# A two-layer encoder trunk on eight cores: the second layer's input and output projections as plain float32 matmuls on unsplit operands

## The chip, the cores and the metric

One Trainium2 chip, all eight of its cores, one program. Each core computes 128 of the 1,024 output rows and all that those rows need; the cores don't exchange anything. The time is device microseconds of the slowest core, in one launch. The kernel before takes 883.34 us (median of 2 runs, 882.71 to 883.96).

## The reference, cut to what matters

Two layers on x of 1024 x 1024 float32. The change touches only the `else` branch, the mixer of layer 1: the products with `o_w_in` (1024 x 1280) and with `o_w_out` (1024 x 1024).

```python
for layer in range(DEPTH):
    if layer % 2 == 0:
        ...                                   # latent + sparse attention, its own projections
    else:
        h = rms_norm(x, o_norm[i]) @ o_w_in[i]
        q, k, v = jnp.split(h, odd_points, axis=-1)
        x = x + swa_mixer(q, k, v, o_qnorm[i], o_knorm[i], o_sinks[i], pos) @ o_w_out[i]
    x = x + conv_ffn(x, f_norm[layer], f_w_up[layer], f_conv_w[layer], f_conv_b[layer], f_w_down[layer])
```

## The kernel before, in words

Phases run one after the other, each a block in which every engine has its own instruction list; a barrier of all engines stands between blocks. The order of work is the order in which each list is written, and semaphores hold it together. The phases that matter here are, in order: `conv_ffn` of layer 0; the input projection of the window mixer (names `window_in_...`); its attention (`window_att_...`); its output projection (`window_out_...`, function `out_projection`); `conv_ffn` of layer 1.

**Split products.** A float32 operand is kept as two float32r parts, hi (the rounded value) and lo (the rest). `split_matmuls` (L154 to L156) then makes three matmuls of one product: hi by hi, lo by hi, hi by lo. `paired_matmuls` (L162, L163) makes two, where both parts of the activations stand side by side in one moving operand. ScalarE writes the hi parts by a copy, VectorE or GpSimd the lo parts by a subtraction.

**Input projection.** 256 tokens in two blocks of 128. The weights come in four groups (`WINDOW_GROUPS`: 256, 512, 256, 256 columns) of eight 128-row chunks; tile 0 and 1 are group 0 for the two token blocks, tiles 2 and 3 group 1, and so on to tile 7. A tile is eight chunks accumulated in one PSUM bank: the stationary operand is a 128 x 128 piece of the activations, the moving one 256 or 512 columns of weights. The raw weights lie in 18 places of `stage`; six chunks of group 0 are loaded during the layer before. ScalarE writes `x_hi` (L2491) and `w_hi` (L282), VectorE `x_lo` (L2524) and part of `w_lo` (L289), GpSimd the rest of `w_lo`. Meanwhile ScalarE, VectorE and TensorE form the sums of squares of the tokens (`SquareSum`); the roots (`rstd`, POOL L226) are applied when a tile leaves PSUM. Each tile then goes through `Heads`: ScalarE squares (L379), VectorE scales and sums (L399, L402, L409), GpSimd takes the root (L418), VectorE multiplies (L462) and does the cosine part of the rotation (L474), GpSimd the sine part (L434, L436), VectorE adds them (L485).

**Output projection.** TensorE turns the mixed heads in four groups of transposes (L2071), ScalarE and VectorE write hi and lo of `mix`, and then eight products c = 0 to 7, each of eight matmul pairs with 128 x 128 weights stationary and 2 x 130 columns moving. Weight chunk c lies in one of four places of `stage`; chunks 0 to 3 are loaded during the attention, 4 to 7 in this phase, and behind them SP issues the first nine loads of layer 1's `conv_ffn` weights (`load_ahead`), four of which go into those same four places. VectorE adds each product to `xT` (two additions, one for each half of the pair) and sums squares.

**Layer 1's conv_ffn** already multiplies raw gate and up weights by unsplit activations (L2209), 130 columns moving.

## Time and profile before

The profiled execution took 882.96 us; the slowest core's span in it is 880.9 us (core 3; the others 872.4 to 880.1), and about 2.1 us lie around it.

| engine | busy us | share of the span | instructions |
|---|---|---|---|
| PE (TensorE matmul) | 744.9 | 85% | 5038 |
| PEld (weight load, overlaps PE) | 662.6 | 75% | 5038 |
| DVE (VectorE) | 608.3 | 69% | 1211 |
| ACT (ScalarE) | 473.9 | 54% | 973 |
| POOL (GpSimd) | 313.5 | 36% | 294 |

DMA moved 101.87 MB at a mean of 116 GB/s. A plain float32 matmul shows in the records as two matmuls and two weight loads: layer 1's gate and up products are 176 matmuls each in the program and 352 records each in the profile. Matmuls are pipelined, so the spacing of their starts tells their cost, and not the duration of one. Idle time in brackets at a row's end is that of the row's engine just before it, with what ended it.

### The profile page before, as it was taken

The page shows a single profiled execution, that of the slowest core. Times are in us where ns is not written, and L with a number is a line of the kernel's source. Part 1 is how long each engine was busy: PE and PEld are TensorE (multiplying, and loading weights), DVE is VectorE, ACT ScalarE, POOL GpSimd, SP SyncE. Part 2 cuts the span into 40 slices and gives each one's busy share as a digit, 9 for nine tenths or more (in the row PEclk, how much of TensorE's full clock was granted, in tenths as well). Part 3 has the DMA queues.
Part 4 walks back from the last instruction along what each step waited for, and adds up shares of the span by engine and source line. Part 5 has one row for each costly group of instructions (what it writes and reads, how often), then busy time and mean ns, then how long its engine had stood idle before and what let it go on. Part 6 is the DMA issues. An engine that isn't in the chain of part 4 may idle for free. (4 is left out here: it accounts for less than half of the span.)

```text
span 880.9 us, 14286 instructions; the slowest of 8 cores (872.4 to 880.9 us)
## 1 busy us (share of the span) xinstructions
PE 744.9 (85%) x5038; PEld 662.6 (75%) x5038; DVE 608.3 (69%) x1211; ACT 473.9 (54%) x973; POOL 313.5 (36%) x294
## 2 busy tenths in 40 slices
PE   3858977675798888998949999999979596699997
PEld 3858964453256667898949999999977596699997
DVE  4897789687979965442377667575658766567776
ACT  4764545464588984654335645555436274144442
POOL 0444374276100061600251232232327814534443
PEclk9988987798878769998969999999988886799999
DMA  8522500200000002001706645554115024499991
GB/s 230 200 48 55 157 20 0 77 0 11 0 1 1 0 1 79 18 1 47 264 25 239 211 161 204 174 185 168 38 42 171 20 77 141 175 327 338 327 323 66
DMA packets 36629, 101.87 MB, mean 116 GB/s; under 512 B 4800, under 2 KB 14672, under 8 KB 35792
## 3 DMA queue, kind: packets, MB, share of 16 engines
q1 hardware_dynamic: 36560, 100.98, 34.4%
q8 instruction: 40, 0.66, 0.3%
q14 instruction: 29, 0.24, 0.1%
HBM read 100.42 MB, written 0.52 MB: 115 GB/s over the span
## 5 line engine op out<-in xcount | busy, mean ns | idle before, releaser
L2319 POOL TENSOR_TENSOR ffn_down_lo<-stage,ffn_down_hi 128x1024 fp32r<-128x1024 f32 x44 | 106.7, 2425 | 189.0 <-ACT ffn_down_hi L2260 188.5
L2266 ACT ACTIVATE ffn_gate_acc<-ffn_gate_psum,cols 128x256 f32<-128x256 f32 (+1 forms) x44 | 22.5, 511 | 114.4 <-PE ffn_gate_psum L156 75.3
L2360 DVE TENSOR_TENSOR ffn_hidden_parts<-ffn_hidden,ffn_hidden_parts 128x256 fp32r<-128x256 f32 (+1 forms) x44 | 76.3, 1734 | 7.0 <-ACT ffn_hidden_parts L2279 7.0
L2330 DVE TENSOR_TENSOR ffn_gate_lo<-stage,ffn_gate_hi 128x1024 fp32r<-128x1024 f32 x22 | 26.9, 1223 | 53.5 <-ACT ffn_gate_hi L2260 53.5
L154 PE MATMUL ffn_gate_psum<-ffn_xn_hi,ffn_gate_hi 128*128 128x258 f32 x176 | 51.8, 294 | 3.9 <-DVE ffn_xn_lo L2347 3.8
L156 PE MATMUL ffn_gate_psum<-ffn_xn_hi,ffn_gate_lo 128*128 128x258 f32 x176 | 50.9, 289 | 0.0
L155 PE MATMUL ffn_gate_psum<-ffn_xn_lo,ffn_gate_hi 128*128 128x258 f32 x176 | 50.6, 288 | 0.0
L154 PE MATMUL ffn_up_psum<-ffn_xn_hi,ffn_up_hi 128*128 128x258 f32 x176 | 50.0, 284 | 0.0
L155 PE MATMUL ffn_up_psum<-ffn_xn_lo,ffn_up_hi 128*128 128x258 f32 x176 | 49.8, 283 | 0.0
L156 PE MATMUL ffn_up_psum<-ffn_xn_hi,ffn_up_lo 128*128 128x258 f32 x176 | 49.8, 283 | 0.0
L154 PE MATMUL ffn_y<-ffn_hidden_parts,ffn_down_hi 128*128 128x256 f32 x176 | 49.5, 281 | 0.0
L155 PE MATMUL ffn_y<-ffn_hidden_parts,ffn_down_hi 128*128 128x256 f32 x176 | 49.3, 280 | 0.0
L156 PE MATMUL ffn_y<-ffn_hidden_parts,ffn_down_lo 128*128 128x256 f32 x176 | 48.9, 278 | 0.0
L2209 PEld LDWEIGHTS ffn_gate_psum<-ffn_scaled_x,stage 128*128 128x128 f32 x352 | 44.1, 196 | 1.7
L2209 PE MATMUL ffn_gate_psum<-ffn_scaled_x,stage 128*128 128x130 f32 x352 | 44.4, 280 | 0.0
L2209 PE MATMUL ffn_up_psum<-ffn_scaled_x,stage 128*128 128x130 f32 x352 | 43.0, 275 | 0.0
L642 DVE CUSTOM_DVE_ANT_0 topk_att_p<-topk_att_scores,global_scores 128x896 f32<-128x896 f32 (+2 forms) x17 | 19.4, 1145 | 33.0 <-PE topk_att_scores L599 33.0
L2209 PEld LDWEIGHTS ffn_up_psum<-ffn_scaled_x,stage 128*128 128x128 f32 x352 | 41.1, 190 | 0.0
L2260 ACT ACTIVATE ffn_down_hi<-stage 128x1024 fp32r<-128x1024 f32 x38 | 40.0, 1052 | 0.0
L2266 ACT ACTIVATE ffn_up_acc<-ffn_up_psum,cols 128x256 f32<-128x256 f32 (+1 forms) x44 | 22.6, 513 | 31.2 <-PE ffn_up_psum L2209 24.0
L621 PE MATMUL latent_att_out<-latent_v,latent_att_pt 128*128 128x64 f32 (+1 forms) x252 | 38.5, 313 | 0.0
L599 PE MATMUL latent_att_scores<-latent_kT,latent_qT 96*128 96x512 f32 (+1 forms) x64 | 37.8, 724 | 0.0
(422 smaller groups left out, 2595.6 us busy)
## 6 DMA issues: line engine op xcount, KB each, us to landing
stage<-in_w_up SPq DMA_DIRECT2D x88, 512.0 KB, 6.4
stage<-in_w_down SPq DMA_DIRECT2D x44, 512.0 KB, 6.2
index_xk<-in_x_keys SPq DMA_DIRECT2D x4, 1024.0 KB, 8.3
global_causal<-in_w_in SPq DMA_DIRECT2D x32, 128.0 KB, 3.4
stage<-in_e_w_out SPq DMA_DIRECT2D x8, 512.0 KB, 5.0
stage<-in_o_w_out SPq DMA_DIRECT2D x8, 512.0 KB, 5.4
stage<-in_o_w_in SPq DMA_DIRECT2D x24, 128.0 KB, 3.1
stage<-in_o_w_in SPq DMA_DIRECT2D x8, 256.0 KB, 6.2
```

Source lines behind the costliest of these rows:

```text
L154: pe.matmul(out, w_hi, x_hi, start=first, stop=False, skip_group_check=shared_bank)
L155: pe.matmul(out, w_hi, x_lo, start=False, stop=False, skip_group_check=shared_bank)
L156: return pe.matmul(out, w_lo, x_hi, start=False, stop=last, skip_group_check=shared_bank)
L599: ins = pe.matmul(self.scores[u % self.depth][0:unit.rows, at:at + n], q, k[:, at:at + n], start=i == 0, stop=i == last)
L621: ins = pe.matmul(self.out[row % 2][0:unit.rows, h * unit.width:(h + 1) * unit.width], self.pt[u % 2][:, i * unit.rows:(i + 1) * unit.rows ...
L642: dve.tensor_tensor_reduce(self.p[u % self.ring][0:unit.rows, 0:unit.n], self.scores[u % self.depth][0:unit.rows, 0:unit.n], unit.mask, 1. ...
L2209: ins = pe.matmul(values(kind, k), raw[kind][:, k % RAW, c * P:(c + 1) * P], scaled_x[:, c], start=c == 0, stop=c == DC - 1)
L2260: act_.activation(hi[kind][:, k % RING[kind]], raw[kind][:, k % RAW], ACT.Copy).then_inc(hi_done[kind], 1)
L2266: act_.activation(acc[kind][:, k % 2], values(kind, k)[:, HALO:n], ACT.Identity, bias=column(kind, None, k), scale=column(kind, TAPS - 1, ...
L2319: pool.tensor_tensor(lo["down"][:, k % RING["down"]], raw["down"][:, k % RAW], hi["down"][:, k % RING["down"]].bitcast(F32), ALU.subtract) ...
L2330: dve.tensor_tensor(lo[kind][:, r], raw[kind][:, k % RAW], hi[kind][:, r].bitcast(F32), ALU.subtract)\
L2360: dve.tensor_tensor(act_lo[:, r], hidden[:, k % 2], act_hi[:, r].bitcast(F32), ALU.subtract)\
```

## The change

The classes `Projection` and `OutWeights` get a switch `split`. It stays on for layer 0 and is off in the window mixer. With it off, no hi and lo parts are made: in the input projection, ScalarE writes `x_scaled` for even chunks and VectorE for odd ones, and TensorE multiplies it by the raw weights; in the output projection ScalarE alone copies the transposes into an unsplit `mix`, TensorE multiplies raw weight chunks by it, and VectorE adds each product once. What waited for a lo part waits for something else: TensorE for the load of a chunk, and the loads into a used place for the product that read it. `out_projection` for layer 0 keeps its split products (258 columns), with `mix` as two tensors in place of one.

```diff
     def load(self, sp, u):                                   # Projection
-        if u >= self.ahead:
+        if u >= self.ahead and self.split:
             self.wait_split(sp, (u - self.ahead) // DC, (u - self.ahead) % DC)
+        elif u >= self.ahead:
+            sp.wait_ge(self.ready, self.last[(u - self.ahead) // DC] + 1)
         self.load_chunk(sp, self.groups, self.raw, self.loaded, u)
...
+            if not self.split:
+                u = DC * g + c
+                if tile == self.first[g]:
+                    pe.wait_ge(self.loaded[u % self.ahead], 16 * (u // self.ahead + 1))
+                ins = pe.matmul(self.bank(tile)[:, 0:n], x(c), self.raw[u % self.ahead][:, 0:n], start=c == 0, stop=c == DC - 1)
+                continue
...
     def load(self, sp, c):                                   # OutWeights
         if c >= self.AHEAD:
-            sp.wait_ge(self.lo_done[c % 2], (c - self.AHEAD) // 2 + 1)
+            self.wait_read(sp, c - self.AHEAD)
...
+    def wait_read(self, eng, c):
+
+        if self.split:
+            eng.wait_ge(self.lo_done[c % 2], c // 2 + 1)
+        else:
+            eng.wait_ge(self.product, c + 1)
...
         c = place - self.places + DC                         # wait_place, ahead of the FFN's loads
         if c >= DC - self.AHEAD:
-            sp.wait_ge(self.lo_done[c % 2], c // 2 + 1)
+            self.wait_read(sp, c)
...
-                    if paired:
-                        dve.tensor_tensor(x, y[c % 3][:, n:2 * n], x, ALU.add).then_inc(half_added, 1)
-                        dve.wait_ge(half_added, c + 1)
                     dve.tensor_tensor(x, y[c % 3][:, 0:n], x, ALU.add).then_inc(added, 1)
...
-                pe.wait_ge(lo_done, TURNS)
+                pe.wait_ge(mix_done, TURNS)
...
+                        if not split:
+                            ins = pe.matmul(y[c % 3][:, 0:n], weights.raw[:, c % AHEAD, f], mix[:, f, at:at + n],
+                                            start=f == 0, stop=f == DC - 1)
...
-                    for c in range(DC):                      # scalar, input projection
-                        act.activation(x_hi[:, c, :], core.xT[:, c, P:L], ACT.Copy, scale=gains[c]).then_inc(x_hi_done, 1)
-                        proj.split_hi(act, 0, [c])
+                    for c in range(0, DC, 2):
+                        act.activation(x_scaled[:, c, :], core.xT[:, c, P:L], ACT.Copy, scale=gains[c]).then_inc(x_done[0], 1)
...
+                    for c in range(1, DC, 2):                # vector
+                        dve.tensor_scalar(x_scaled[:, c, :], core.xT[:, c, P:L], gains[c], None, ALU.mult).then_inc(x_done[1], 1)
```

How the rows stand on the engines. VectorE at the start of the input projection, before; `window_in_x_lo` is the lo part of the activations, `square_total` belongs to the sums of squares, `w_lo` is the lo part of a weight group, `window_k` is the first tile's way through `Heads`:

```order
L2524 SCALAR_TENSOR_TENSOR window_in_x_lo<-xT,cols,window_in_x_hi 128x256 x8
L207 COPY window_in_square_total<-window_in_square 128x256
L210 TENSOR_TENSOR window_in_square_total<-window_in_square_total,window_in_square 128x256 x7
L220 TENSOR_SCALAR window_in_square_mean<-window_in_sum 128x2
L289 TENSOR_TENSOR window_in_w_lo<-stage,window_in_w_hi 128x512 x4
L399 SCALAR_TENSOR_TENSOR window_k<-window_in_tile,rstd,gains 128x128
```

And the same place of the change:

```order
L2531 TENSOR_SCALAR window_in_x_scaled<-xT,cols 128x256 x4
L207 COPY window_in_square_total<-window_in_square 128x256
L210 TENSOR_TENSOR window_in_square_total<-window_in_square_total,window_in_square 128x256 x7
L220 TENSOR_SCALAR window_in_square_mean<-window_in_sum 128x2
L407 SCALAR_TENSOR_TENSOR window_k<-window_in_tile,rstd,gains 128x128
```

Eight dependent operations become four independent ones, and no weight work stands between the sums and the first tile's heads; two more pieces of `w_lo`, ahead of tiles 2 and 3, are gone in the same way.

ScalarE in the output projection, before (`window_out_mix` is the copy of a transposed group, `w_hi` the hi part of a weight chunk, `square` a square for the sums):

```order
L2023 ACTIVATE window_out_mix<-window_out_turned 128x4x128
L1974 ACTIVATE window_out_weights_w_hi<-stage 128x1024
L2023 ACTIVATE window_out_mix<-window_out_turned 128x4x128
L1974 ACTIVATE window_out_weights_w_hi<-stage 128x1024
L2023 ACTIVATE window_out_mix<-window_out_turned 128x4x2 x2
L1974 ACTIVATE window_out_weights_w_hi<-stage 128x1024 x3
L201 ACTIVATE window_out_square<-xT 128x130
```

And of the change, with the TensorE rows that follow on it:

```order
L2041 ACTIVATE window_out_mix<-window_out_turned 128x4x128 x2
L2041 ACTIVATE window_out_mix<-window_out_turned 128x4x2 x2
L201 ACTIVATE window_out_square<-xT 128x130 x8
```

```order
L2086 MATMUL window_out_turned<-ident,window_q 128x128 x16
L2098 MATMUL window_out_y<-window_out_mix,stage 128x130 x64
L215 MATMUL window_out_sum<-ones,window_out_square_total 128x1 x2
```

The four copies stand in one piece, and 64 plain matmuls stand where 128 matmuls of 260 columns were.

SP in the output projection, with its waits (a retired name shows for each semaphore; `latent_heads_w_lo_by_vector` and `..._by_gpsimd` are the two lo counters of the weights), before:

```order
L1956 DMA stage<-in_o_w_out 128x1024 [waits latent_heads_w_lo_by_vector]
L1956 DMA stage<-in_o_w_out 128x1024 [waits latent_heads_w_lo_by_gpsimd]
...
L2104 DMA stage<-in_w_up 128x1024 x2
L2104 DMA stage<-in_w_down 128x1024 [waits latent_heads_w_lo_by_gpsimd]
```

And of the change, where `latent_heads_w_hi_done` is the retired name of the product counter:

```order
L1965 DMA stage<-in_o_w_out 128x1024 [waits latent_heads_w_hi_done] x4
L2122 DMA stage<-in_w_up 128x1024 x2
L2122 DMA stage<-in_w_down 128x1024 [waits latent_heads_w_hi_done]
```

The sequence of loads is the same; each of the four weight loads now waits for a product of TensorE, and the loads into their places behind them do so too.

## Rows read from the trace of the kernel before

**Rows 1.** Stretches (first: columns): busy us (count), TensorE clock, DMA share, GB/s
```profile
core 3: us, PE busy (x) PEld busy (x) DVE busy (x) ACT busy (x) POOL busy (x), PEclk, DMA share, GB/s
654.90:662.20 7.30, 6.09 (x21) 5.01 (x22) 7.03 (x9) 5.93 (x17) 6.84 (x8) 0.53 0.77 207
...
669.10:672.10 3.00, 3.00 (x8) 2.30 (x7) 2.96 (x5) 3.00 (x11) 3.00 (x2) 0.50 0.53 169
672.30:692.60 20.30, 20.30 (x137) 18.81 (x136) 18.42 (x41) 5.93 (x16) 19.44 (x24) 1.00 0.07 22
...
731.40:737.80 6.40, 3.65 (x16) 3.25 (x16) 3.64 (x6) 5.00 (x8) 3.50 (x2) 0.50 0.07 6
737.80:740.60 2.80, 2.80 (x13) 2.80 (x14) 2.80 (x1) 0.00 (x0) 2.02 (x1) 0.50 0.79 255
```

**Rows 2.** Timeline (start us, us, engine, line), start of the input projection
```profile
654.35 0.51 ACT L2491 ACTIVATE window_in_x_hi<-xT,cols 128x256 fp32r<-128x256 f32 x1 [9.35 <-PEq L147]
656.11 0.55 PE L154 MATMUL window_in_tile<-window_in_w_hi,window_in_x_hi 128*128 128x256 f32 x1 [5.51 <-POOL window_in_w_lo L289]
...
668.33 0.50 PE L154 MATMUL window_in_tile<-window_in_w_hi,window_in_x_hi 128*128 128x512 f32 x1 [1.72 <-DVE window_in_w_lo L289]
674.85 2.83 DVE L289 TENSOR_TENSOR window_in_w_lo<-stage,window_in_w_hi 128x256 fp32r<-128x256 f32 x4
```

**Rows 3.** Timeline, end of the input projection: last matmul, last heads, next block
```profile
692.33 0.28 PE L156 MATMUL window_in_tile<-window_in_w_hi,window_in_x_lo 128*128 128x256 f32 x1
692.66 0.47 ACT L379 ACTIVATE window_in_heads_work<-window_in_tile,rstd 128x256 f32<-128x256 f32 x1 [2.41 <-PE window_in_tile L156]
695.59 0.48 DVE L399 SCALAR_TENSOR_TENSOR window_q<-window_in_tile,rstd,gains 128x256 f32<-128x256 f32 x1
696.43 0.18 DVE L409 TENSOR_SCALAR window_in_head_mean<-window_in_head_total 128x4 f32<-128x4 f32 x1
696.69 1.28 POOL L418 TENSOR_TENSOR window_in_head_rstd<-window_in_head_mean,minus_half 128x4 f32<-128x4 f32 x1
697.95 0.45 POOL L434 TENSOR_TENSOR window_in_heads_work<-window_q,rope 128x128 f32<-128x128 f32 x1
700.27 0.42 DVE L485 TENSOR_TENSOR window_q<-window_in_heads_work 128x256 f32<-128x256 f32 x1 [0.41 <-POOL window_in_heads_work L436]
```

**Rows 4.** Timeline: plain float32 matmuls of other phases (each record half a matmul)
```profile
289.69 1.94 PE L599 MATMUL latent_att_scores<-latent_kT,latent_qT 96*128 96x512 f32 x4
...
793.51 1.95 PE L2209 MATMUL ffn_gate_psum<-ffn_scaled_x,stage 128*128 128x130 f32 x16
...
797.00 0.48 PE L154 MATMUL ffn_y<-ffn_down_hi,ffn_hidden_parts 128*128 128x512 f32 x1
```

**Rows 5.** One line's instructions (ns min/median/max, first and last start), plain weight loads
```profile
L2209 PEld LDWEIGHTS ffn_gate_psum<-ffn_scaled_x,stage x352: 187/190/338, 764.8 to 869.7; 128*128 128x128 f32 x176
```

**Rows 6.** Timeline, output projection: transposes, copies, first and last product, sums
```profile
731.41 3.65 PE L2071 MATMUL window_out_turned<-ident,window_q 128*128 128x128 f32 x16 [4.45 <-PEq L147]
735.40 0.25 ACT L2023 ACTIVATE window_out_mix<-window_out_turned 128x8 fp32r<-128x8 f32 x2
737.80 0.58 PE L162 MATMUL window_out_y<-window_out_mix,window_out_weights_w_hi 128*128 128x260 f32 x1 [2.75 <-DVE window_out_mix L2045]
754.45 0.28 PE L163 MATMUL window_out_y<-window_out_mix,window_out_weights_w_lo 128*128 128x260 f32 x1
755.09 0.29 DVE L2056 TENSOR_TENSOR xT<-window_out_y,xT 128x130 f32<-128x130 f32 x1
756.11 0.61 PE L215 MATMUL window_out_sum<-ones,window_out_square_total 128*128 128x1 f32 x4 [1.39 <-DVE window_out_square_total L210]
764.96 3.45 PE L2209 MATMUL ffn_gate_psum<-ffn_scaled_x,stage 128*128 128x130 f32 x16
```

**Rows 7.** SP's issues, and time to landing of L1956's loads (512 KB each)
```profile
750.97 0.33 SPq L2104 DMA_DIRECT2D stage<-in_w_down  x1
DMA to landing us min/median/max: 3.3/5.4/6.9
```

More of the change, by code:

```diff
@@ L230, with __init__ @@
 class Projection:
-    def __init__(self, core, ph, gain_column, groups, tiles, banks, raw, loaded=None, slots=2):
+    def __init__(self, core, ph, gain_column, groups, tiles, banks, raw, loaded=None, slots=2, split=True):
         self.core, self.gain, self.groups, self.tiles, self.banks = core, gain_column, groups, tiles, banks
-        self.raw, self.ahead, self.slots = raw, len(raw), slots
-        wide = [max(w.shape[2] for w in groups[s::slots]) for s in range(slots)]
+        self.raw, self.ahead, self.slots, self.split = raw, len(raw), slots, split
+        wide = [max(w.shape[2] for w in groups[s::slots]) for s in range(slots if split else 0)]
         self.hi = [ph.sbuf(f"w_hi{s}", [P, DC, n], F32R) for s, n in enumerate(wide)]
@@ L1996, in out_projection @@
         squares = SquareSum(core, ph, ph.psum("sum", GROUP), start, n)
-        added, half_added = ph.sem("added"), ph.sem("half_added")
+        added = ph.sem("added")
+        mix_done = lo_done if split else hi_done
         TURNS = 2 * len(blocks)
@@ L2022, in _ @@
                     f, s, src = place(t)
-                    act.activation(hi[:, f, s], src, ACT.Copy).then_inc(hi_done, 1)
-                    if t < 2 and weights.early + t < AHEAD:
+                    act.activation((hi if split else mix)[:, f, s], src, ACT.Copy).then_inc(hi_done, 1)
+                    if split and t < 2 and weights.early + t < AHEAD:
                         weights.split_hi(act, weights.early + t)
-                for c in range(weights.early + 2, AHEAD):
+                for c in range(weights.early + 2, AHEAD if split else 0):
                     weights.split_hi(act, c)
                 for c in range(DC):
-                    if c + AHEAD < DC:
+                    if split and c + AHEAD < DC:
                         weights.split_hi(act, c + AHEAD)
@@ L2034, in _ @@
             def _(pool):
-                for c in range(weights.early, DC):
+                for c in range(weights.early, DC if split else 0):
                     if c % 2 == 0:
@@ L2041, in _ @@
             def _(dve):
-                for t in range(TURNS):
+                for t in range(TURNS if split else 0):
                     dve.wait_ge(hi_done, t + 1)
@@ L2048, in _ @@
                 for c in range(DC):
-                    if c % 2 == 0 and weights.early <= c + 3 < DC:
+                    if split and c % 2 == 0 and weights.early <= c + 3 < DC:
                         weights.split_lo(dve, c + 3)
@@ L2072, in _ @@
                     ins.then_inc(turns, 1)
-                pe.wait_ge(lo_done, TURNS)
+                pe.wait_ge(mix_done, TURNS)
                 for c in range(DC):
-                    pe.wait_ge(weights.lo_done[c % 2], c // 2 + 1)
+                    if split:
+                        pe.wait_ge(weights.lo_done[c % 2], c // 2 + 1)
+                    else:
+                        pe.wait_ge(weights.loaded[c % AHEAD], 16 * (c // AHEAD + 1))
                     if c >= 3:
```

53 lines of the change are left out of this document (18 added, 35 removed).

## Prediction, made before the changed kernel ran

> **What bounds the kernel now.** I read the windows view first, over the stretch from the end of layer 0's FFN to the start of layer 1's, then the timeline of each engine in it, then SP's queue. In the input projection TensorE bounds only a part. It starts 1.76 us after ScalarE's first instruction (654.35 to 656.11), since ScalarE makes `x_hi`, then VectorE `x_lo` and GpSimd `w_lo` [rows 2]; it idles again for 1.72 us ahead of tile 2 for a `w_lo` [rows 2]; and its clock is at the lower level (1.2 GHz, granted 0.50 to 0.53) until 662.2 and once more from 669.1 to 672.1, behind that gap [rows 1]. From 672.3 to 692.6 it is full at 2.4 GHz, but VectorE (18.42 of 20.30 us) and GpSimd (19.44) are full beside it [rows 1], so the heads fall behind: the last tile is ready at 692.6, and its last addition ends at 700.69, 8.1 us later [rows 3]. VectorE's end is what the barrier waits for. In the output projection TensorE's transposes end at 735.06, the products begin at 737.80 (ScalarE and VectorE have weight parts between the parts of `mix`), and run without a gap to 754.57 (last start 754.45 plus a spacing of 0.12) [rows 6]. Attention between the two is not touched. Layer 1's FFN starts when the roots of the sums are there, whatever the clock says, and should be moved as a whole.
>
> **Price of a plain matmul.** It is two records. In layer 1's FFN, 32 of them (gate and up, 130 columns) stand from 793.51 to 797.00, 0.109 us each at 2.4 GHz, which is two cycles a column [rows 4]. By columns that is 0.215 us for 256 and 0.43 for 512. The nearest 512-column row, four records in 1.94 us, bounds it above at 0.485, since that span holds the last one's whole pipeline [rows 4]; below, two cycles a column is the floor and I use it.
>
> **Input projection, TensorE.** 48 matmuls of 256 columns and 16 of 512: 96 x 0.215 + 32 x 0.43 = 34.4 us, where the upper bound gives 96 x 0.2425 + 32 x 0.485 = 38.8. The sums of squares take 0.6 (the same four tiny records) [rows 6]. Start: ScalarE's first copy ends at 654.86 [rows 2], so 654.95. TensorE has been idle for over 4 us by then, as it was ahead of the transposes, which ran at 1.2 GHz [rows 1, 6]. I let the low clock last 5 us (the nearest rows: 6.1 from 656.11 to 662.2, and 3.0 from 669.1) [rows 1, 2]; it costs half of that, 2.5, bounds 1.5 and 3.3. Nothing else should stop it: six chunks are loaded ahead, the other two of tile 0 have 5 us, group 1 is issued at once, and the 14 chunks that now wait for tiles 1 and 3 come two tiles before their use. End: 654.95 + 34.4 + 0.6 + 2.5 = 692.45, against 692.6. So TensorE has more to do and loses its waits; that is even.
>
> **Input projection, the tail.** Gone are the eight `x_lo` of VectorE (four scalings stand for them), its twelve `w_lo` (four of 256 columns took 2.83 us [rows 2]) and all twenty of GpSimd. A 256-column tile comes every 16 x 0.215 = 3.4 us; VectorE needs about 2.3 for it (1.02, then three operations of 0.42) and GpSimd 2.2 (1.28 and twice 0.45) [rows 3], so the heads keep up, and only the last tile's own chain is left: square 0.47; scale, sum and mean 1.02 (695.59 to 696.61); root 1.28, taken as 1.15 with less beside it; multiply, as long as the addition, 0.42; sine 0.45 twice; addition 0.42; hand-overs 0.3 [rows 3]. The parts add up to 4.7 in place of 8.1: **3.4, with the 0.15 above 3.5 us saved** (2.5 to 4.0 for the tail alone; with the bounds of the matmuls -1 to 5). This cover goes if VectorE or GpSimd is late: every us of theirs is then one of the end.
>
> **Output projection.** (a) The copies of `mix` follow the transposes: 735.06 plus a short copy (two took 0.25), so the products start at 735.35 and not 737.80: **2.45 saved** [rows 6]. (b) 64 plain matmuls are 128 x 0.109 = 14.0 us at 2.4 GHz. Before, the low clock stood for 2.8 us behind the first product [rows 1]; I keep that, 1.4 us, so 15.4 against 16.8: **1.4 saved**, bounds 0 (5.6 us low) and 2.8 (none). (c) One addition less in the last step: **0.3 saved** [rows 6].
>
> **The loads.** Load c = 4 was issued early, on a lo part; now it waits for product 0 (738.5) and is needed three products of 1.75 us later, at 743.75: 5.25 us. A load of this size lands in 3.3, 5.4 or 6.9 us (least, median, most) [rows 7]. The longer ones are of loads issued four in a row; here they come 1.75 us apart, so I take 3.3 to 4 and no wait; the longest would cost 1.65. The Trainium skill (DMA: Bandwidth & Descriptors, Anatomy of one DMA) puts a DMA at 2.0 us fixed plus bytes over 436 GB/s, on GpSimd's path; as an estimate that is 3.2 us for 512 KB, beside the 3.3 of the shortest here, and by it, too, nothing is added to the sum. Queued behind SP's waits are the nine FFN loads: the last came at 750.97 [rows 7] and, in the same count, comes at about 750.8 now, on product 7, while the FFN itself starts 4 us earlier. Its ninth tile is needed two rounds of some 5 us in, so that is hidden; without this cover it would cost what is late, 1 to 3 us.
>
> **Sum.** 3.5 + 2.45 + 1.4 + 0.3 = 7.6 us. The profiled execution is at 882.96, 0.4 under the median of the runs shown; 883.3 - 7.6 = **875.7 us**, 0.9% less.
>
> **A rule against it.** In layer 1's FFN the 32 records of 0.109 us hold 32 weight loads of 0.19 us, which therefore lie beside the matmuls [rows 4, 5]. The Trainium skill (TensorE: Matmul & The Clock Gate, Part 3, The mechanism) says that a weight load overlaps running matmuls only where its row group differs, which it doesn't here. By that rule each new record would cost its columns and its load. The trace does not agree: 0.109 us is less than one load.
>
> **The rivals.**
> 1. **Loads turn round too slowly.** One weight load lands at the longest time seen, 6.9 us, and TensorE waits 1.65 us at c = 4: 877.4. For it: SP now stands behind TensorE, and DMA was at 255 GB/s there already [rows 1]. Against it: the spacing. It decides from 5.25 us to landing.
> 2. **The clock comes back sooner.** TensorE is dense from its first instruction: 3.0 us low in place of 5 at the input (1.0 us), none at the output (1.4): 873.3. For it: the low stretch behind a gap lasted 3.0 [rows 1]. Against it: layer 1's first gate product, 16 dense plain records, is low throughout, 3.45 us [rows 6].
> 3. **The heads' tail stays.** VectorE and GpSimd keep the last tile's 8.1 us through their own order, and the input projection gives 0.1 in place of 3.5: 879.1. For it: both were full to the end [rows 1]. Against it: the count above, 2.3 us of work in a period of 3.4.
> 4. **Slower than before: the raw weights' loads come into the open.** 256 new records (128 and 128); 30 ns uncovered in each eats the 7.6 us, and the whole 0.19 of each [rows 5] gives 875.7 + 48.6 = 924. Against it: the same form, 128 x 130 on raw weights, shows 1 ns above the floor [rows 4]; for it only that 256 and 512 columns with activations stationary are not in the trace with 128 rows.
>
> **Chances.** Forecast 0.62, rival 1 0.10, rival 2 0.12, rival 3 0.11, rival 4 0.05. The range takes in rivals 1 to 3 and the bounds of clock and tail: 872.0 to 881.0; beyond it stand rival 4 and bounds that add up. 2% of this time, about what a measurement of this kernel can tell from no change, is 17.7 us; no case but a part of rival 4 gets there: faster 0.01, same 0.97, slower 0.02.
>
> **What would show it.** In the profile of the changed kernel: TensorE's first matmul of the input projection about 0.6 us behind ScalarE's first copy; no gap ahead of tile 2; 0.215 and 0.43 us a record; the last addition of the heads under 5 us behind the last matmul; the first product of the output projection at most 0.4 us behind the last transpose, with no wait at c = 4; layer 1's FFN unchanged in length. Wrong would be: records over 0.23 us, a last addition 8 us behind, a wait for DMA in the output projection, or a longer FFN.

## The result, and the profile after

| | median us | runs | range |
|---|---|---|---|
| before | 884.48 | 15 | 881.78 to 946.72 |
| after | 875.77 | 16 | 872.22 to 897.97 |

The ratio is 0.9901 (95% interval 0.9876 to 0.9926), a gain of 1%, on a forecast of 875.7 in a range of 872.0 to 881.0. That 875.77 meets the forecast to 0.1 us is luck: the gain is 8.7 us where 7.6 was forecast, and the kernel before came out 1.2 us above the 883.3 that the forecast started from. The profiled execution took 875.05 us. Its slowest core is core 0 with a span of 873.1 us, where that of before was core 3 with 880.9.

The page's busy times, for the table of before:

```profile
PE 745.6 (85%) x4974; PEld 655.5 (75%) x4974; DVE 577.2 (66%) x1179; ACT 453.7 (52%) x929; POOL 281.6 (32%) x270
```

TensorE is as busy as before (744.9); what fell is VectorE (by 31 us), ScalarE (20) and GpSimd (32). So the gain isn't in less matmul work. It is in what TensorE and the barriers had waited for, as the stretches below show.

The stretches view of core 0, columns as in [rows 1]: three pieces of the input projection, then three of the output projection:

```profile
653.70:658.30 4.60, 4.54 (x12) 3.33 (x12) 3.09 (x10) 3.97 (x11) 0.00 (x0) 0.63 0.52 101
658.50:663.00 4.50, 4.43 (x22) 3.95 (x22) 0.64 (x2) 0.14 (x1) 0.00 (x0) 1.00 0.98 341
663.30:691.00 27.70, 27.70 (x99) 18.35 (x99) 16.69 (x43) 3.94 (x9) 15.22 (x20) 1.00 0.30 91
731.40:734.00 2.60, 2.60 (x16) 2.60 (x17) 0.00 (x0) 0.00 (x0) 0.00 (x0) 0.70 0.00 0
734.00:741.50 7.50, 7.35 (x66) 7.15 (x65) 1.82 (x8) 1.25 (x4) 0.00 (x0) 1.00 0.67 198
742.50:748.20 5.70, 5.63 (x48) 5.43 (x48) 0.99 (x5) 0.62 (x2) 0.00 (x0) 1.00 1.00 287
```

Where TensorE, VectorE and GpSimd had all been full [rows 1], now TensorE alone is (27.70 of 27.70); VectorE and GpSimd have 11 and 12.5 us to spare there. The timeline of core 0 at the start of the input projection, the last tile on its way through `Heads`, and the last addition, to be held against [rows 2, 3]:

```profile
653.19 1.70 ACT L2508 ACTIVATE window_in_x_scaled<-xT,cols 128x256 f32<-128x256 f32 x4 [9.36 <-PEq L147]
653.75 4.54 PE L307 MATMUL window_in_tile<-stage,window_in_x_scaled 128*128 128x256 f32 x12 [4.32 <-ACT window_in_x_scaled L2508]
...
663.32 27.79 PE L307 MATMUL window_in_tile<-stage,window_in_x_scaled 128*128 128x512 f32 x96
...
687.70 0.47 ACT L387 ACTIVATE window_in_heads_work<-window_in_tile,rstd 128x256 f32<-128x256 f32 x1 [2.98 <-PE window_in_tile L307]
691.15 0.47 ACT L387 ACTIVATE window_in_heads_work<-window_in_tile,rstd 128x256 f32<-128x256 f32 x1 [2.98 <-PE window_in_tile L307]
...
696.24 0.43 DVE L493 TENSOR_TENSOR window_q<-window_in_heads_work 128x256 f32<-128x256 f32 x1 [0.41 <-POOL window_in_heads_work L444]
```

The first matmul follows ScalarE's first copy by 0.56 us, no gap stands ahead of tile 2, tiles come 3.45 us apart (687.70, 691.15), and the last addition ends 5.5 us behind the last tile's square (691.15 to 696.67), where it was 8.0 [rows 3]. The 96 records from 663.32 to 691.11 are 64 of 256 columns and 32 of 512, which is 64 x 0.215 + 32 x 0.43 = 27.5 us: the price of a plain record holds. The output projection, against [rows 6], and the time to landing of the four loads that waited for a product:

```profile
727.48 3.65 PE L2086 MATMUL window_out_turned<-ident,window_q 128*128 128x128 f32 x16 [4.59 <-PEq L147]
731.40 9.95 PE L2098 MATMUL window_out_y<-window_out_mix,stage 128*128 128x130 f32 x80 [0.27 <-ACT window_out_mix L2041]
742.53 5.63 PE L2098 MATMUL window_out_y<-window_out_mix,stage 128*128 128x130 f32 x48 [1.18 <-DMA stage<-in_o_w_out]
...
DMA to landing us min/median/max: 3.7/5.7/6.5
```

TensorE idles 0.27 us ahead of the first product, and not 2.75; but at c = 5 TensorE waits 1.18 us for a load. Such a wait stands in six of the eight cores, 0.22 to 1.18 us. Each such load has three products of time, about 5.3 us. Over all cores the first of the four landed in 3.3 to 5.1 us and none of them made a wait; the other three landed in 4.4 to 6.5 us.

**All eight cores.** The prediction's sum was made on core 3, the slowest of before. This table (worked out from the first and last starts of each tile's instructions, core by core) shows that it wasn't typical. Lengths are from start to start in us; "A" is the last split gate matmul of layer 0's FFN, "B" the first gate matmul of layer 1's, "attention" ScalarE's first query split.

| stretch | before, core 3 | before, mean | after, mean (least to most) | means' difference |
|---|---|---|---|---|
| A to first matmul of the input projection | 17.2 | 17.2 | 16.0 (15.9 to 16.0) | -1.2 |
| first to last matmul of it | 36.2 | 35.5 | 36.6 (36.5 to 37.0) | +1.1 |
| last matmul to attention | 9.6 | 10.5 | 7.2 (7.1 to 7.2) | -3.3 |
| attention to first transpose | 29.4 | 29.4 | 29.4 (29.0 to 29.6) | 0 |
| first transpose to first product | 6.4 | 6.4 | 3.9 (3.9 on all) | -2.5 |
| first to last product's matmul | 16.6 | 17.9 | 15.9 (15.5 to 16.5) | -2.0 |
| last product's matmul to B | 10.5 | 10.5 | 9.9 (8.0 to 10.3) | -0.6 |
| A to B | 126.0 | 127.3 | 118.9 (116.8 to 120.3) | -8.4 |
| B to last gate matmul of layer 1 | 104.8 | 104.2 | 104.8 (104.2 to 105.5) | +0.6 |

So 8.4 us are gained up to B, and layer 1's FFN gives 0.6 of them back; what makes it longer isn't shown.

The experiments ran on three further chips; on two of them every execution, of the kernel before too (921.12 and 908.51 us), had a lower mean granted clock (0.86 to 0.88 in the mean of a kernel's runs) than the kernel before had here (0.90), so totals are compared within one chip, and across chips only stretches. I call them chips 2, 3 and 4.

### The profile page after: what moved, and what is told of

It is laid out like the page before. It is cut to its first block and busy times, and to the rows that moved or that the text cites. A ratio compares the mean times of both kernels' runs of the same rounds, so it can differ in the third digit from the quotient of the medians.

```text
span 873.1 us, 14054 instructions; the slowest of 8 cores (864.7 to 873.1 us)
## 1 busy us (share of the span) xinstructions
PE 745.6 (85%) x4974; PEld 655.5 (75%) x4974; DVE 577.2 (66%) x1179; ACT 453.7 (52%) x929; POOL 281.6 (32%) x270
## 3 DMA queue, kind: packets, MB, share of 16 engines
q1 hardware_dynamic: 36560, 100.98, 35.3%
## 5 line engine op out<-in xcount | busy, mean ns | idle before, releaser
L307 PE MATMUL window_in_tile<-stage,window_in_x_scaled 128*128 128x256 f32 (+1 forms) x128 | 36.9, 450 | 4.6 <-ACT window_in_x_scaled L2508 4.3
```

The source lines that it names most:

```text
L307: ins = pe.matmul(self.bank(tile)[:, 0:n], x(c), self.raw[u % self.ahead][:, 0:n], start=c == 0, stop=c == DC - 1)
```

## Experiments

### One half at a time (chip 2, chip 3, chip 4)

Against the changed kernel, the input half goes back to the `OutWeights` and `out_projection` of before:

```diff
-        out_weights = OutWeights(core, out_phase, held, t["o_w_out"], 0, split=False)
+        out_weights = OutWeights(core, out_phase, held, t["o_w_out"], 0)
```

The output half goes back to the split input projection, with its `x_hi`, `x_lo` and weight parts in their old order:

```diff
-                              in_weights.raw, in_weights.loaded, split=False)
+                              in_weights.raw, in_weights.loaded, slots=len(WINDOW_GROUPS))
```

> Only the input projection is changed; the output projection keeps its split products. In the two profiles so far, mean of the eight cores, the stretch from layer 0's last gate matmul to the first query split of the attention is 63.1 us before and 59.7 changed, and the stretch from the first transpose of the output projection to the first gate matmul of layer 1 is 34.8 before and 29.7 changed. My theory (the two parts are independent, each saves its own waits): 59.7 and 34.8, 3.4 us less than before in all, about 880. The rival (the input projection's gain is given back at the next barrier or in the next phase): 59.7 but a longer attention or output projection, and no difference in all.

> Only the output projection is changed; the input projection keeps its split products. My theory: 63.1 us and 29.7 us for the two stretches named with the other half of the change, 5.1 us less than before in all, about 878.5; with the other half it adds up to the 8.4 us that the two profiles show. The rival (the later loads of layer 1's FFN weights only fit because the input part has changed something too, or the FFN pays for them): the gate matmul comes 5 us sooner, but the FFN lasts longer and less than 3 us are left.

On chip 2: input half 920.68 us, output half 914.06, before 921.12. A to B is 127.4 and 122.5. The output half behaves as on the first chip (first transpose to product 3.8, products 16.0, to B 10.3). In the input half the start (16.0) and the tail (7.2) do too, but the matmuls take 36.9 to 42.1 us, a mean of 39.8 where the first chip had 36.6, and that eats the gain. So I repeated each half on another chip.

> The change in the input projection alone; the output projection is that of the kernel before. It repeats the first experiment, whose profile showed the plain matmuls of this projection at a granted clock of 0.81 for a part of their time (its length from first to last matmul 36.9 to 42.1 us on the eight cores, where the changed kernel had 36.4 to 37.0). Theory A, the plain stretch costs what TensorE's clock makes of it: where the granted clock is 1.00 from 5 us after the first matmul on, the length is 36.5 us, the tail 7.2, and this half gives about 3.4 us (A to B 127.3 - 3.4 = 123.9 us on a core, ratio 0.996). Theory B, something else than the clock stretched it (it comes with the output projection of before): the length is over 38 us also at a clock of 1.00, and the half gives nothing.

Chip 3, before 883.25: 883.69 us, ratio 0.9997 (0.9965 to 1.0028). The matmuls take 36.6 us again and A to B 124.2, 3.1 less than the 127.3 of before: theory A for the stretch. The mean span of the cores at a granted clock of at least 0.895 is 873.9 where the kernel before has 877.1 on this chip (70 of 88 cores, 126 of 136), 3.2 less. The median of the slowest core doesn't show it. In the profiled execution the view of the cores says why:

```profile
core 0: 876.2 us, clock 0.910
core 1: 869.6 us, clock 0.913
...
core 4: 886.5 us, clock 0.886
core 5: 880.4 us, clock 0.886
```

Cores 4 and 5 set the time, and theirs was lost ahead of the change: A stands at 645.1 on core 4 and at 631.1 on core 1. The stretches view of core 4 shows a part of where:

```profile
72.00:129.00 57.00, 52.57 (x370) 50.14 (x370) 40.61 (x114) 26.17 (x66) 23.34 (x43) 0.81 0.34 89
```

In all, these two cores stand at 0.81 for 111 and 114 us, all of it before layer 0's FFN, in a part of the program that the change leaves as it was. Below 0.895 were 18 of the 88 core spans of this kernel and 10 of the 136 of before. Whether the change has a part in that isn't settled.

> The change in the output projection alone, the input projection is that of the kernel before. Theory A, the halves are independent and add up: mean span 877.1 - 4.7 = 872.4 for a core at a clock of 0.90 and more, A to B 122.4, the time 878.5 (ratio 0.9945); and with its split input projection it has as few cores at a lower clock as the kernel before (10 in 136), where the input half alone had 18 in 88. Theory B, the halves share something (the loads of the output weights, the clock): the mean span falls by 8 or by less than 3.

Chip 4, before 908.51: 903.4 us, ratio 0.9944 (0.9917 to 0.9971); A to B 122.8 (theory A), and the mean span 893.9 against 898.6, 4.7 less. In ratio and mean span theory A holds; its count of cores can't be tried on a chip whose clock is low throughout.

### The changed kernel on chip 4

> The changed kernel once more, beside the kernels that follow, so that they can be read against it on one chip. Both theories: 875.8 in the median, the mean span of a core at a granted clock of 0.90 and more 869.2 (877.1 for the kernel before, 873.9 for the input half alone). If some other value stands here on this chip, the three kernels below are read against that.

902.9 us and not 875.8, so the three kernels of this chip are read against it. The ratio is 0.9933 (0.9908 to 0.9958), against 0.9901 on the first chip. The mean span is 893.1, 5.6 less than before, so by this measure the input half adds 0.9 us to the output half's 4.7; A to B shows nothing of it (123.2 against 122.8), and the two ratios have intervals that overlap. What the input half gains at its start and in its tail (1.2 and 3.1 us) it loses in one stretch: its matmuls take 40.3 us (39.1 to 41.6) and the split ones of the output half's kernel 35.6 on the same chip. Stretches of core 2 of the changed kernel, and then of core 2 of the output half, the columns as in [rows 1]:

```profile
675.00:680.00 5.00, 5.00 (x12) 2.20 (x11) 1.27 (x6) 0.00 (x0) 1.95 (x4) 0.88 0.57 177
680.00:685.00 5.00, 5.00 (x11) 2.12 (x10) 2.86 (x8) 0.69 (x1) 2.20 (x3) 0.81 0.00 0
685.00:690.00 5.00, 5.00 (x14) 2.79 (x13) 0.71 (x2) 0.69 (x1) 0.00 (x0) 0.81 0.05 17
```

```profile
680.00:685.00 5.00, 5.00 (x24) 4.12 (x23) 4.23 (x9) 2.64 (x8) 5.00 (x9) 1.00 0.22 68
685.00:690.00 5.00, 5.00 (x34) 4.53 (x33) 4.90 (x13) 1.20 (x3) 4.76 (x6) 1.00 0.00 0
690.00:695.00 5.00, 5.00 (x44) 5.00 (x43) 4.31 (x10) 0.95 (x2) 5.00 (x6) 1.00 0.01 3
```

The plain matmuls run at 0.81 of 2.4 GHz, the split ones, dense too, at 1.00. That is so of this stretch, and not of the form everywhere. In layer 0's FFN, whose products are all split, six of the eight cores stand at 0.81 for 78 to 94 us, with either kernel; core 2 of the output half:

```profile
526.00:541.00 15.00, 15.00 (x115) 15.00 (x114) 8.14 (x12) 7.39 (x12) 2.64 (x2) 0.81 0.58 211
```

And on chip 2 two cores had 7.6 us of it within the split projection. Why the plain projection meets it more often isn't shown. Layer 1's FFN runs at 0.81 for much of its length on this chip with every kernel (B to its last gate matmul 116 to 118 us, and not 104). The Trainium skill (TensorE: Matmul & The Clock Gate, Part 1, Seeing it yourself) tells of a limiter that takes a whole die to 13/16 of the clock once three of its cores run dense matmuls. 13/16 is the 0.81 seen here. What is not as it says: on the first chip all eight cores ran the same stretch in 36.5 to 37.0 us, core 0 at 1.00 as shown, on chip 3 (below) cores 6 and 7 were slowed while 4 and 5 of the same die were not, and on this chip cores 2 and 3 had about 90 us at 0.81 in layer 0's FFN, where cores 0 and 1 of their die had none.

### Why the tail got shorter: two tries

`e3_busy` is the changed kernel with subtractions of no use on VectorE and GpSimd, where `w_lo` of groups 1 to 3 was made:

```diff
+                    for c in (2, 4, 6):
+                        busy_512(pool, busy[0], c)
...
+                        if 2 <= tile < 4:
+                            for c in range(1, DC, 2):
+                                busy_256(pool, busy[0], c, tile)
...
+                    for c in range(0, DC, 2):
+                        busy_512(dve, busy[1], c)
```

> The changed kernel, in which VectorE and GpSimd do subtractions of the size and at the places of the weights' lo parts for groups 1 to 3 (12 and 11 of them) whose results nobody reads. TensorE's work and waits are those of the changed kernel. My theory (the heads' tail became shorter since these operations left VectorE and GpSimd): from the last matmul of the input projection to the first query split it takes 7.2 us in the changed kernel and 10.5 in the one before; it goes back to 9.5 to 10.5, with TensorE's own 36.6 us unchanged. The rival (the tail became shorter since tiles now come every 3.4 us and not every 2.9, so the heads would keep up anyway): it stays at 7.2 to 8.

915.4 us on chip 2, and the tail from the last matmul to attention is 7.4 to 7.5, where it is 7.2 without them, so with tiles at the changed kernel's spacing those operations don't make it long. They did load the engines (core 0):

```profile
662.00:690.00 28.00, 28.00 (x91) 18.08 (x90) 22.41 (x52) 3.47 (x8) 23.43 (x29) 0.90 0.26 75
```

VectorE 22.41 and GpSimd 23.43 of 28 us, and the heads still keep up: the last tiles come 3.45 us apart here. One reserve: on this chip, at its lower clock, the two wide tiles came 7.5 to 8.4 us apart, where the first chip had 6.9, which gave the heads more time. `e7_half` turns the other screw, the spacing. It leaves out the products of chunks 1, 3 and 5 of every tile:

```diff
+            if not self.split and c % 2 and c != DC - 1:
+                if tile == self.first[g]:
+                    u = DC * g + c
+                    pe.wait_ge(self.loaded[u % self.ahead], 16 * (u // self.ahead + 1))
+                continue
```

> Leaves out the products of chunks 1, 3 and 5 of every tile of the input projection, 5 of 8 remain; all loads, all heads and all else stay. It asks what bounds the plain input projection. Theory A, TensorE alone: its 34.4 us at full speed become 21.5 and the length from first to last matmul falls from 36.5 to about 24, the tail grows only where VectorE and GpSimd (16.7 and 15.2 busy us in 27.7) cannot follow. Theory B, the heads bound it already: the length and the tail together (43.7 us now) stay within 3 us. By the count of VectorE and GpSimd I expect between: length 26, tail 10, so 36 together, which would say that TensorE bounds it and that 7 to 8 us of its 13 are the most that less TensorE work could still give.

868.89 us on chip 3, and near what I expected (26 and 10): the matmuls take 27.7 us (25.6 to 31.0) in place of 36.6, and the tail grows from 7.2 to 10.3 (9.3 to 11.0), close to the 10.5 of before. The squares of the last two tiles and the last addition on core 4:

```profile
671.30 0.47 ACT L392 ACTIVATE window_in_heads_work<-window_in_tile,rstd 128x256 f32<-128x256 f32 x1 [2.36 <-PE window_in_tile L312]
673.46 0.47 ACT L392 ACTIVATE window_in_heads_work<-window_in_tile,rstd 128x256 f32<-128x256 f32 x1 [1.68 <-PE window_in_tile L312]
...
681.72 0.43 DVE L498 TENSOR_TENSOR window_q<-window_in_heads_work 128x256 f32<-128x256 f32 x1 [0.41 <-POOL window_in_heads_work L449]
```

With 2.16 us between tiles the last addition ends 8.7 us behind the square (core 3 of before 8.0), with no weight split on any engine. The same on core 0 of the kernel before, whose squares are 2.88 us apart:

```profile
684.73 0.47 ACT L379 ACTIVATE window_in_heads_work<-window_in_tile,rstd 128x256 f32<-128x256 f32 x1 [2.40 <-PE window_in_tile L156]
687.61 0.47 ACT L379 ACTIVATE window_in_heads_work<-window_in_tile,rstd 128x256 f32<-128x256 f32 x1 [2.40 <-PE window_in_tile L156]
...
696.19 0.42 DVE L485 TENSOR_TENSOR window_q<-window_in_heads_work 128x256 f32<-128x256 f32 x1 [0.41 <-POOL window_in_heads_work L436]
```

9.0 us. But the two are long for different reasons. In `e7_half` the tiles come faster than the heads' own pace: additions follow one another by 2.23 us there, tiles by 2.16. Before, they came more slowly than that pace. VectorE on core 0 of the kernel before, with its last `w_lo` and its first operation on the last two tiles, and then its first operation on the last tile in the changed kernel:

```profile
676.40 1.68 DVE L289 TENSOR_TENSOR window_in_w_lo<-stage,window_in_w_hi 128x256 fp32r<-128x256 f32 x4
...
689.29 0.48 DVE L399 SCALAR_TENSOR_TENSOR window_q<-window_in_tile,rstd,gains 128x256 f32<-128x256 f32 x1
691.51 0.48 DVE L399 SCALAR_TENSOR_TENSOR window_q<-window_in_tile,rstd,gains 128x256 f32<-128x256 f32 x1
```

```profile
691.72 0.48 DVE L407 SCALAR_TENSOR_TENSOR window_q<-window_in_tile,rstd,gains 128x256 f32<-128x256 f32 x1 [1.31 <-ACT window_in_heads_work L387]
```

VectorE takes 2.22 us a tile (689.29 to 691.51) where tiles come 2.88 apart, so it catches up by 0.66 a tile, and still comes to the last tile 3.9 us behind its square (687.61). In the changed kernel it had idled 1.31 us and starts 0.57 us behind the square (691.15). From there to the end both take nearly the same, 5.1 and 4.95 us. So the lag was made earlier, among the weight parts, and 2.88 us a tile were too short to work it off. My estimate of the shares on this core: take the squares where they were before, and let the additions follow as on core 4 of `e7_half` (that of tile 1 ends 2.5 us behind the square of tile 3, the next six end 4.0, 3.4, 2.2, 2.2, 2.75 and 0.85 us behind one another). Then the last addition ends 6.5 us behind the last square. Of the 3.5 us between 9.0 and 5.5 that gives about 2.5 to the split work and 1.0 to the spacing. No run takes the split work away at a spacing of 2.88, so this split isn't shown; what `e3_busy` shows is that with tiles 3.45 us apart and more the work costs 0.3 us (5.8 for 5.5).

At full clock the split tile is the cheaper one on TensorE, three matmuls of 0.12 a chunk against two records of 0.215, and the slower TensorE lets the heads catch up. `e7_half` says too how much is left: 8.9 us less of TensorE bring the end of the heads forward by 5.7 (43.8 to 38.1).

### The loads of the output weights

```diff
-    def __init__(self, core, ph, held, w, early, split=True):
+    def __init__(self, core, ph, held, w, early, split=True, ahead=4):
+        self.AHEAD = ahead
...
-        out_weights = OutWeights(core, out_phase, held, t["o_w_out"], 0, split=False)
+        out_weights = OutWeights(core, out_phase, held, t["o_w_out"], 0, split=False, ahead=8)
```

> The changed kernel with eight places of the stage for the output weights in place of four, so that all eight chunks are loaded during the attention and no load waits for a product. My theory (the turnaround of the four places costs TensorE a wait on some cores): the products, 15.5 to 16.5 us from first to last start in the changed kernel and 15.9 in the mean, take 15.0 on all cores, without a wait for DMA, 0.9 us less. The rival (the low clock at the start makes the difference to 14.0 and the loads cost nothing): 15.6 to 15.9 as they are. A second rival: the first FFN loads come later than now, since their places are read later, and layer 1's FFN starts or runs later by 1 us or more.

914.04 us on chip 2. No core waits for a load, and the products take 15.0 us (14.3 to 16.2) where the kernels with four places have 16.0 on that chip. B doesn't gain more than that: the rest of the way is 10.4. The same 0.9 us stands on chip 4, with the diagonals of the next section (15.0 against 15.9). Where the clock is at its upper level from the first product on, as on core 1 of the kernel with two additions below, they are one piece of 14.56 us:

```profile
728.90 14.56 PE L2099 MATMUL window_out_y<-window_out_mix,stage 128*128 128x130 f32 x128 [0.27 <-ACT window_out_mix L2042]
```

### From the last product to layer 1's first gate product

In the table above one core (4), whose down weight landed late, had 8.0 us there, and the others 10.2. On core 0 of the changed kernel the timeline shows VectorE's two diagonals beside GpSimd's split:

```profile
751.82 3.58 DVE L2383 SCALAR_TENSOR_TENSOR ffn_diagonals<-ident,rstd,valid 128x128 f32<-128x128 f32 x2 [1.80 <-PEq L147]
752.91 2.34 POOL L2337 TENSOR_TENSOR ffn_down_lo<-stage,ffn_down_hi 128x1024 fp32r<-128x1024 f32 x1
755.45 1.01 PE L2254 MATMUL ffn_up_psum<-ffn_diagonals,ones 128*128 128x128 f32 x4 [5.63 <-DVE ffn_diagonals L2383]
```

One line was added to GpSimd in `conv_ffn`, ahead of its first split of a down weight:

```diff
+                pool.wait_ge(diagonal, len(groups))
```

> In both layers' FFN GpSimd waits for VectorE's diagonals before it makes its first split of a down weight. In the changed kernel VectorE starts those diagonals while GpSimd works on its first split, and each takes longer; TensorE's first use of them stood 5.6 us idle. On one core of the changed kernel, where the down weight landed late, the way from the last product of the output projection to the first gate product was 8.0 us in place of 10.2. Theory A, the two engines slow each other down there: it is 8.0 on all cores, 2.2 us less in layer 1 and 0 to 2.2 in layer 0, 871 to 873.6 beside 875.8. Theory B, the late load only moved the work: 10.2 stays and the time is 875.8 give or take 1, or later where the split is then missed by the down products.

876.41 us on chip 3, ratio 0.9894 (0.9842 to 0.9947), four runs. The way is 7.2 us (6.8 to 7.2 over the cores), 3.0 less, more than theory A's 2.2. The median is above its 873.6, and the ratio shows no gain over the changed kernel's 0.9901; 10 of 32 core spans are below 0.895, and the other 22 have a mean of 867.0, 2.2 under the 869.2 of the changed kernel on the first chip, which is only a hint, being across chips. Core 0:

```profile
747.20 0.61 DVE L2384 SCALAR_TENSOR_TENSOR ffn_diagonals<-ident,rstd,valid 128x128 f32<-128x128 f32 x2 [1.80 <-PEq L147]
747.88 1.04 POOL L2334 CAST ffn_down_hi<-stage 128x1024 fp32r<-128x1024 f32 x1 [1.71 <-DVE ffn_diagonals L2384]
```

The same two operations last 0.61 us and not 3.58. Taken one by one, the first had lasted 1.16 us, beside a copy of 1.04 on GpSimd, and the second 2.50, beside the subtraction of 2.34; alone each lasts 0.35. The Trainium skill (SBUF — State Buffer, SBUF: two separate sides) has it that a VectorE operation with two SBUF inputs and a GpSimd operation that reads SBUF shut each other out for a whole instruction; the trace agrees, 3.58 against 0.61. The kernel before has the same 3.58, so this was there to be had all along.

### Keeping the clock up, and all together

```diff
+def keep_warm(core, pe, bank, times):
+    for _ in range(times):
+        pe.matmul(bank[:, 0:2 * P], core.ident[:, :], core.valid[:, 0:2 * P], start=True, stop=True)
```

> The changed kernel with three additions: eight places of their own order for the output weights' loads (so that none waits for a product), GpSimd behind VectorE's diagonals, and dummy plain matmuls, whose result nobody reads, where TensorE is idle ahead of work (6 at the end of layer 0's FFN, 1 at the start of the input projection, 6 at the end of the attention, 4 behind the last product, 3 at the start of layer 1's FFN). Theory A, the low clock at the starts is a matter of TensorE's idle time: it is gone at the input projection (1.7 us), the transposes (1.75), the first products (0.8) and the first gate product (1.7), with the loads' 0.9 and the diagonals' 2.2: some 5 to 9 us in all, 867 to 871. Theory B, idle stretches longer than what the dummies fill let the clock fall anyway: only loads and diagonals count, 3 us, 872.8. Theory C, the dummies delay what comes behind them and each start is later: 876 or more.

On chip 3: 886.81 us in the median of eight runs, 868.14 in the one run in which no pair of cores had a lower clock. On the six undisturbed cores of the profiled execution A to B is 110.9 to 114.7, on cores 6 and 7 126.0 and 126.8, with the matmuls of the input projection at 41.8 and 43.2 us. Core 0 and core 6:

```profile
core 0: 856.4 us, clock 0.926
...
core 6: 883.0 us, clock 0.890
```

```profile
665.00:670.00 5.00, 5.00 (x11) 2.02 (x10) 2.11 (x6) 0.69 (x1) 0.55 (x1) 0.81 0.04 13
```

Theory A holds on an undisturbed core, and on this chip the pair at 0.81 takes the gain from the slowest core. Its parts: start of the matmuls 0.5 us earlier, their length 35.3 (1.3 less), first transpose to first product 2.2 (1.7 less), products 14.4 (1.5 less, loads and clock), last product's matmul to B 7.4 on core 3 (2.8 less, which is the diagonals'). That is 7.8 together, and A to B on core 0 is 8.0 less than the changed kernel's mean on the first chip. The dummies alone, and the other two alone:

> The changed kernel with the dummy plain matmuls alone, whose result nobody reads (6 at the end of layer 0's FFN, 1 ahead of the input projection, 6 at the end of the attention, 4 behind the last product, 3 at the start of layer 1's FFN). Theory A, the low clock at the starts comes from TensorE's idle time, and costs nothing else: A to B 5 us less (114), mean span of a core at a clock of 0.90 and more 864, and the time 871. Theory B, with more dense plain work the granted clock falls for a pair of cores in most executions, as it did in 7 of 8 of the kernel with all three additions: most executions have a pair of cores at 0.90 or less and the median is 880 or more, though A to B on the other cores is 114.

> The changed kernel with eight places for the output weights and with GpSimd behind VectorE's diagonals, no dummy matmuls. Theory A, the two gains are those of the single runs and add up (loads 0.9 on the products, diagonals 3.0 on the way from the last product to the first gate product): A to B from 118.9 to 115.0, the time 871.9, mean span 865.3. Theory B, the earlier first gate product meets loads that land late (three of the FFN's loads now go into places that are free only behind the last products): A to B no lower than 117, the time 874 or more.

Both on chip 4, beside the changed kernel's 902.9 us and mean span of 893.1:

| kernel | median us | ratio to before (95%) | mean span | A to B, mean |
|---|---|---|---|---|
| changed | 902.9 | 0.9933 (0.9908 to 0.9958) | 893.1 | 123.2 |
| dummies alone | 899.61 | 0.9891 (0.9859 to 0.9923) | 889.3 | 119.2 |
| eight places and diagonals | 899.15 | 0.9892 (0.9863 to 0.9920) | 890.2 | 118.9 |

The loads and diagonals add up in A to B, 4.3 us (theory A), and bring 3.75 in the median. The dummies bring 4.0 in A to B (theory A had 5) and 3.3 in the median; they don't drive this chip's clock lower (mean 0.883 against 0.875, and 187 us a core at 0.81 against 180 in the profiled executions), so theory B falls here, and on chip 3 the pairs came with the kernel that has only the diagonals too (10 of 32 core spans below 0.895). What makes a pair fall on chip 3 stays open. Each of the two has a lower median than the changed kernel, by about 0.4%, with intervals that still overlap a little.

## Why the prediction was right, point by point

- **Sum.** 7.6 us forecast on core 3; its A to B of 126.0 less 7.6 is 118.4, and the changed kernel's mean is 118.9. The medians differ by 8.7. Core 3 was the fastest of before between A and B and the slowest in the whole, since its A stands latest (638.9, others 629.8 to 637.3): the typical core gained 8.4, 0.8 more than the sum. A part of that is the clock behind the first product: it had stayed low for 2.9 us on core 3, and for 5.9 to 6.2 on five of the other cores. Core 0 of before, whose first product starts at 733.72:

```profile
733.40:739.40 6.00, 5.68 (x26) 5.68 (x27) 4.01 (x6) 1.14 (x3) 2.34 (x1) 0.50 0.72 246
```

- **Price of a plain matmul**: right for 256 and 512 columns, 0.215 and 0.43 (27.5 worked out, 27.79 seen, with the last one's pipeline). The 128 records of 130 columns start 0.112 us apart at 2.4 GHz and not 0.109, which is 0.3 us in all.
- **Input, TensorE.** The start gains 1.2, as forecast. The low clock ended 4.6 us behind the first matmul and its 12 records show 0.63, not 0.5. It cost 1.7 us (36.5 less 34.4 and the sums' 0.6, plus the last record of 0.2), where I had 2.5 and bounds of 1.5 to 3.3. That term was sized too high.
- **Input, the tail**: 5.6 us from the ready tile (691.11 to 696.67), and I had 4.7. The mechanism is right (the heads keep up at 3.45 us a tile). The size is off, since VectorE and GpSimd work beside each other on the last two tiles, and the last tile's sine part stands behind that of the tile before (0.3 us). In the trace of after the multiply lasts 0.60 and not 0.42, the sine's two 0.63 each and not 0.45; they last as long in that of before, so this could have been read there. It saved 2.5 us on core 3 (3.4 forecast), within its own bounds at the low end, and 3.3 to 3.4 on the typical core, whose tail had been 9.0. The step gave two reasons, the operations that are gone and the spacing of the tiles. At 3.45 us the first isn't needed (`e3_busy`); at the old 2.88 the weight parts were what VectorE had not worked off by the last tile, some 2.5 of 3.5 us by the estimate above.
- **Output (a)**: 2.5 (2.45 forecast). **(c)**: 0.35 (0.3).
- **Output (b)**: 0.7 on core 3, 1.4 forecast. The low clock cost 0.8 to 1.0 us (0.70 over 2.6 us on core 0), not 1.4, which helps; the 0.3 us of the price and the loads are against it. **The step that failed is the loads' "no wait"**. The text took a landing of 3.3 to 4 us, and that held for the first of the four loads on most cores only; the others took 4.4 to 6.5 where about 5.3 were free. So rival 1's wait is there on six cores, later than it placed it (c = 5 to 7 in place of 4) and smaller (0.22 to 1.18 us, not 1.65). Eight places are worth 0.9 us. I had taken the landing time near the shortest row, since the issues are spaced. The 3.3 and the 6.9 of [rows 7] are also not this phase's: that line issues layer 0's output weights too, and both stand there. The four loads of this phase on core 3 had taken 4.8 to 5.5 us before, and over all cores 4.2 to 6.3, so they don't land later in the changed kernel; they are needed sooner. What makes them slow isn't shown; the core's DMA engines were busy for 0.67 of the first stretch and all of the second.
- **Rival 2**, the clock, is right in part in both places, by 0.8 and about 0.5 us. **Rival 3** is out: the tail fell. **Rival 4** is out: 128 loads of 0.19 us lie beside the records of the input projection, of which those of 256 columns take 0.215, and so does the rule against the change, as for [rows 4, 5].
- **FFN**: forecast unchanged, and 0.6 us longer, 104.8 against 104.2.
- What the text didn't see is a granted clock of 0.81, which on chips 2 and 4 the plain input projection met in every profiled execution and the split one almost never. On chip 4 the input half then gave 0.9 us of its 3.4 by the mean span and nothing by A to B. The ratio there is 0.9933 and not 0.9901; the two intervals overlap.

## What to carry to other kernels

Dropping a split pays where the split's helpers are what TensorE waits for, even if TensorE itself gets more to do; look at which engines are full together, and at the spacing of what they hand over. Make the sum on a typical core, not on the slowest one: which core is slowest was decided elsewhere. And measure a change that makes one stretch of TensorE longer on more than one chip: the same stretch was granted 1.00 on one and 0.81 on another, and the gain of the input half hung on it.

## What was not expected of the hardware

- On chip 4 the plain float32 projection ran at a granted clock of 0.81 for 8 to 23 us on every core and the float32r one in the same place at 1.00 (40.3 and 35.6 us), while layer 0's FFN, all float32r, had 78 us and more at 0.81 on six cores.
- Two VectorE operations of 128 x 128 with two SBUF inputs: 0.61 us alone, 3.58 beside a GpSimd copy and subtraction.
- Seven dummy matmuls around a barrier (six at the end of one phase, one at the start of the next) raised the clock at the start of the next phase and gave 1.3 to 1.6 us in 35; six ahead of the transposes gave 1.7 in 3.9.
- Loads of 512 KB that follow one another at 1.8 us still land in 3.3 to 6.5 us, the second to fourth of them in 4.4 at the least.
